# Prompt recurrence: order of the work on TensorE, VectorE and ScalarE, and PSUM banks of the transposed operands

**Profile.** How to read it: one execution, slowest core, us unless ns; L and a number is a source line. 1 busy time by engine, 2 the same in 40 slices (tenths; PEclk the granted TensorE clock), 3 DMA queues, 4 the chain that set the end, 5 groups by cost and what they waited for, 6 DMA issues and landing times.

```text
span 1641.4 us, 29432 instructions
## 1 busy us (share of the span) xinstructions
PE 1548.5 (94%) x11992; PEld 1451.3 (88%) x11992; DVE 746.3 (45%) x1235; ACT 602.5 (37%) x932; POOL 154.9 (9%) x188
## 2 busy tenths in 40 slices
PE   4999978887799999999999999899999999999999
PEld 4999977776677999999999986677789999999999
DVE  5577355654376444444323344455524444444222
ACT  4455532221242444343222253456624434442111
POOL 1000022220411000000001000153111000000000
PEclk9899989898599999999999999999979999999999
DMA  5223200002024223322323232155422233322332
GB/s 184 65 81 99 78 1 1 1 1 111 6 71 156 89 90 89 97 95 86 101 89 96 68 92 78 59 171 158 134 78 86 90 94 97 90 89 84 97 92 75
DMA packets 46275, 140.28 MB, mean 85 GB/s; under 512 B 6706, under 2 KB 16018, under 8 KB 45042
## 3 DMA queue, kind: packets, MB, share of 16 engines
q1 hardware_dynamic: 39842, 114.38, 22.7%
q0 software_dynamic: 6064, 20.60, 4.0%
q10 hardware_dynamic: 288, 4.19, 0.7%
HBM read 130.34 MB, written 7.76 MB: 84 GB/s over the span
## 4 chain that ended last, share of the span: by engine, by line
PE 89%; DVE 5%; ACT 3%; issue 1%; DMA 1%; POOL 0%; SPq 0%; DVEq 0%; ACTq 0%
PE PS L502 87%; PE PS L956 1%; DVE arena L1680 1%; DMA ptab<-in_page_table 1%; DMA arena<-in_s_gdn 1%; DVE arena L1707 0%; POOL arena L434 0%; DVE arena L1598 0%; ACT rinv L1098 0%; DVE xnl L1602 0%; DVE sqsum L1502 0%; ACT arena L1433 0%; ACT rinv L1100 0%; ACT arena L1245 0%; DVE arena L1741 0%
## 5 line engine op out<-in xcount | busy, mean ns | idle before, releaser
L502 PE MATMUL PS<-xnh,wsplit 128*128 128x260 f32 x3904 | 637.4, 285 | 6.7 <-DVE xnl L1602 4.1
L502 PEld LDWEIGHTS PS<-xnh,wsplit 128*128 128x128 f32 x3904 | 541.3, 190 | 8.5 <-issue 7.4
L502 PE MATMUL PS<-xnl,wsplit 128*128 128x260 f32 x1952 | 394.8, 284 | 0.0
L1111 ACT ACTIVATE wsplit<-wring 128x1024 fp32r<-128x1024 f32 x176 | 182.8, 1041 | 464.5 <-PE PS L502 457.9
L1544 DVE TENSOR_TENSOR wsplit<-wring,wsplit 128x1024 fp32r<-128x1024 f32 x176 | 210.9, 1200 | 246.6 <-ACT wsplit L1111 246.5
L502 PEld LDWEIGHTS PS<-xnl,wsplit 128*128 128x128 f32 x1952 | 302.5, 190 | 0.0
L502 PE MATMUL PS<-arena 128*128 128x128 f32 (+8 forms) x1424 | 229.8, 316 | 29.5 <-DVE arena L1680 5.6
L502 PEld LDWEIGHTS PS<-arena 128*128 128x128 f32 (+1 forms) x1424 | 199.7, 219 | 60.1 <-issue 21.6
L502 PE MATMUL PS<-hidh,wsplit 128*128 128x260 f32 x1408 | 226.6, 283 | 0.0
L502 PEld LDWEIGHTS PS<-hidh,wsplit 128*128 128x128 f32 x1408 | 192.9, 188 | 0.0
L502 PE MATMUL PS<-hidl,wsplit 128*128 128x260 f32 x704 | 141.3, 282 | 0.0
(11 more groups left out here) (349 smaller groups left out, 1641.9 us busy)
## 6 DMA issues: line engine op xcount, KB each, us to landing
wring<-in_w_gu SPq DMA_DIRECT2D x88, 512.0 KB, 3.5
wring<-in_w_dn SPq DMA_DIRECT2D x32, 512.0 KB, 3.5
wring<-in_w_proj SPq DMA_DIRECT2D x28, 512.0 KB, 3.6
wring<-in_w_dn SPq DMA_DIRECT2D x16, 384.0 KB, 3.1
wring<-in_w_outa SPq DMA_DIRECT2D x8, 512.0 KB, 3.6
wring<-in_w_inc SPq DMA_DIRECT2D x8, 512.0 KB, 3.6
wring<-in_w_uq SPq DMA_DIRECT2D x8, 512.0 KB, 4.7
wring<-in_w_outc SPq DMA_DIRECT2D x8, 512.0 KB, 3.9
```

Source lines behind the costliest of these rows:

```text
L502: return pe.matmul(out, lhsT, rhs, start=start, stop=stop)
L1111: act.activation(dst[:, 0:w], wring[u][:, 0:w], ACT.Copy).then_inc(s('w_hi'), 1)
```

**Timings so far.**

| what | value |
|---|---|
| time, median of 3 runs | 1647.71 us (1645.3 to 1648.59) |
| the profiled execution, its own time | 1643.05 us |
| its span in the profile | 1641.4 us |
| mean granted clock of TensorE | 0.957 of full |
| busy over the span: TensorE / VectorE / ScalarE / GpSimd | 94% / 45% / 37% / 9% |
| share of the chain that ended last: TensorE / VectorE / ScalarE | 89% / 5% / 3% |

**Task.**

```python
def gated_delta_chunked(q, k, v, g, beta, S0, chunk):
    def step(S, inp):
        ...
        cum = jnp.cumsum(gi, axis=-1)
        decay = jnp.exp(jnp.where(incl, cum[..., :, None] - cum[..., None, :], -jnp.inf))
        kb = ki * bi[..., None]
        lower = jnp.where(strict, jnp.einsum('bhid,bhjd->bhij', kb, ki) * decay, 0.0)
        rhs = jnp.concatenate([vi * bi[..., None], kb * jnp.exp(cum)[..., None]], axis=-1)
        sol = lax.linalg.triangular_solve(eye + lower, rhs, left_side=True, lower=True, unit_diagonal=True)
        u, w = sol[..., :dv], sol[..., dv:]
        v_new = u - w @ S
        attn = jnp.einsum('bhid,bhjd->bhij', qi, ki) * decay
        o = (qi * jnp.exp(cum)[..., None]) @ S + attn @ v_new
        last = cum[..., -1:]
        S = S * jnp.exp(last)[..., None] + jnp.einsum('bhjd,bhjv->bhdv', ki * jnp.exp(last - cum)[..., None], v_new)
        return S, jnp.swapaxes(o, 1, 2)

def ssd_chunked(x, dt, A, Bh, Ch, h0, chunk):
    def step(h, inp):
        ...
        seg = jnp.exp(jnp.where(incl, cum_h[..., :, None] - cum_h[..., None, :], -jnp.inf))
        scores = jnp.einsum('bihn,bjhn->bhij', ci, bi) * seg
        y = (jnp.einsum('bhij,bjhp->bihp', scores, xi)
             + jnp.einsum('bihn,bhpn->bihp', ci, h) * jnp.exp(cum)[..., None])
        last = cum[:, -1:]
        h = h * jnp.exp(last[:, 0])[..., None, None] + jnp.einsum(
            'bjhn,bjhp->bhpn', bi * jnp.exp(last - cum)[..., None], xi)
        return h, y
```

**Patch.** The head's first four decays (DeltaNet) are made, masked and exponentiated ahead of the other eight, and ScalarE's exponential of the masked decays comes ahead of that of the raw ones. VectorE takes the other eight after `lt`, four ahead of `xinvt` and four behind it, and `attnt` behind the scaled keys. The key-key and key-query products of the next chunk are issued in the tail of the present one. The transposed values go to bank 2 after the first Y products, in place of bank 7 in the head; the transposed B goes to bank 0, in place of bank 2. The second half of the inversion swaps banks 6 and 7. The scaled queries of the SSD (`ce`) release TensorE one group at a time.

```diff
--- before.py
+++ after.py
@@ -55,7 +55,7 @@
 
 
 UPDATES = [(0,), (1,), (2,), (3,), (4,), (5,), (6, 7), ()]
-INV_BANKS = ((3, 4, 5), (6, 7, 2))
+INV_BANKS = ((3, 4, 5), (7, 6, 2))
 
 FBASE = {'proj': 0, 'outa': 28, 'gu0': 36, 'dn0': 80, 'inc': 104, 'uq': 112, 'outc': 118, 'gu1': 126, 'dn1': 170}
 HBASE = {0: 0, 'outa': 8, 1: 16, 2: 24, 'outc': 32, 3: 40}
@@ -602,57 +602,66 @@
             for p in range(2):
                 pe.wait_ge(tile_taken[p], 14)
             pe.wait_ge(s('ln_ready'), R_L2 + 8)
+
+            def key_key(c):
+
+                for h in range(GH):
+                    k_ = hid[:, TK + h, c * 128:(c + 1) * 128]
+                    ins = mm(PS[:, 4, h * 128:(h + 1) * 128], k_, k_)
+                ins.then_inc(s('kk_mm'), 1)
+
+            def key_query(c):
+
+                for h in range(GH):
+                    ins = mm(PS[:, 5, h * 128:(h + 1) * 128], hid[:, TK + h, c * 128:(c + 1) * 128], hid[:, TQ + h, c * 128:(c + 1) * 128])
+                ins.then_inc(s('qk_mm'), 1)
             for c in range(NCH):
                 ts = slice(c * 128, (c + 1) * 128)
+
+                def decays(heads):
+
+                    for h in heads:
+                        ins = mm(PS[:, h // 4, (h % 4) * 128:(h % 4 + 1) * 128],
+                                 la[:, c, h:h + 1].broadcast_to([128, 128]), const('triu'))
+                    ins.then_inc(s('cumB_mm'), 1)
                 if c:
                     pe.wait_ge(s('yt_taken'), c)
-                    pe.wait_ge(s('h_ready'), c)
-                    pe.wait_ge(s('ot_taken'), c)
-                for h in range(NDEC):
-                    ins = mm(PS[:, h // 4, (h % 4) * 128:(h % 4 + 1) * 128],
-                             la[:, c, h:h + 1].broadcast_to([128, 128]), const('triu'))
-                ins.then_inc(s('cumB_mm'), 1)
+                decays(range(GH))
                 if c:
                     pe.wait_ge(s('w_ready'), c)
                 for h in range(GH):
                     ins = mm(PS[:, 3, h * 128:(h + 1) * 128], beta[:, c, h:h + 1].broadcast_to([128, 128]), ident)
                 ins.then_inc(s('betaB_mm'), 1)
-                if c:
-                    pe.wait_ge(s('x_ready'), 2 * LV * c)
-                for h in range(GH):
-                    ins = mm(PS[:, 4, h * 128:(h + 1) * 128], hid[:, TK + h, ts], hid[:, TK + h, ts])
-                ins.then_inc(s('kk_mm'), 1)
-                for h in range(GH):
-                    ins = mm(PS[:, 5, h * 128:(h + 1) * 128], hid[:, TK + h, ts], hid[:, TQ + h, ts])
-                ins.then_inc(s('qk_mm'), 1)
-                if c:
+                if c == 0:
+                    key_key(0)
+                else:
+                    pe.wait_ge(s('h_ready'), c)
+                    pe.wait_ge(s('ot_taken'), c)
+                decays(range(GH, NDEC))
+                if c == 0:
+                    key_query(0)
+                else:
                     pe.wait_ge(s('vnew_ready'), c)
                 for h in range(GH):
                     ins = pe.transpose(PS[:, 6, h * 128:(h + 1) * 128], hid[:, TK + h, ts], ident)
                 ins.then_inc(s('ktm_mm'), 1)
-                if c:
-                    pe.wait_ge(s('s_ready'), c)
-                for h in range(GH):
-                    ins = pe.transpose(PS[:, 7, h * 128:(h + 1) * 128], hid[:, TV + h, ts], ident)
-                ins.then_inc(s('vtm_mm'), 1)
-
-                pe.wait_ge(s('ecum_ready'), 2 * c + 2)
-                pe.wait_ge(s('arg_ready'), 2 * c + 2)
-                for g in range(SG):
-                    ins = mm(PS[:, 0, g * 128:(g + 1) * 128], hid[:, TB + g, ts], hid[:, TC + g, ts])
-                ins.then_inc(s('bc_mm'), 1)
-                for m in range(4):
-                    ins = pe.transpose(PS[:, 1, m * 128:(m + 1) * 128], hid[:, TX + m, ts], ident)
-                ins.then_inc(s('xtm_mm'), 1)
-                for g in range(SG):
-                    ins = pe.transpose(PS[:, 2, g * 128:(g + 1) * 128], hid[:, TB + g, ts], ident)
-                ins.then_inc(s('btm_mm'), 1)
 
                 pe.wait_ge(s('mt_ready'), (LV + 1) * c + 1)
                 pe.wait_ge(s('bm_ready'), c + 1)
                 for h in range(GH):
                     ins = mm(PS[:, 3, h * 128:(h + 1) * 128], mt[:, 0, h * 128:(h + 1) * 128], ident)
                 ins.then_inc(s('xinit_mm'), 1)
+
+                pe.wait_ge(s('ecum_ready'), 2 * c + 2)
+                pe.wait_ge(s('arg_ready'), 2 * c + 2)
+                for g in range(SG):
+                    mm(PS[:, 0, g * 128:(g + 1) * 128], hid[:, TB + g, ts], hid[:, TC + g, ts])
+                for g in range(SG):
+                    ins = pe.transpose(PS[:, 0, 256 + g * 128:384 + g * 128], hid[:, TB + g, ts], ident)
+                ins.then_inc(s('btm_mm'), 1)
+                for m in range(4):
+                    ins = pe.transpose(PS[:, 1, m * 128:(m + 1) * 128], hid[:, TX + m, ts], ident)
+                ins.then_inc(s('xtm_mm'), 1)
                 pe.wait_ge(s('xinit_ready'), c + 1)
 
 
@@ -662,18 +671,22 @@
                         n = 2 * (LV * c + l) + half
                         if l:
                             pe.wait_ge(s('x_ready'), n - 1)
-                        elif half:
-                            pe.wait_ge(s('kvs_ready'), c + 1)
-                            pe.wait_ge(s('btm_ready'), c + 1)
+                        elif half and c:
+                            pe.wait_ge(s('s_ready'), c)
                         for h in (2 * half, 2 * half + 1):
                             hs_ = slice(h * 128, (h + 1) * 128)
                             ins = mm(PS[:, by_, hs_], mt[:, l + 1, hs_], xinv[:, hs_])
                         ins.then_inc(s('y_mm'), 1)
                     if l == 0:
+                        for h in range(GH):
+                            ins = pe.transpose(PS[:, 2, h * 128:(h + 1) * 128], hid[:, TV + h, ts], ident)
+                        ins.then_inc(s('vtm_mm'), 1)
                         pe.wait_ge(s('lt_ready'), c + 1)
                         pe.wait_ge(s('attn_ready'), c + 1)
                     for half, (by_, bp, bpt) in enumerate(INV_BANKS):
                         pe.wait_ge(s('y_ready'), 2 * (LV * c + l) + half + 1)
+                        if l == 0 and half:
+                            pe.wait_ge(s('kvs_ready'), 2 * c + 2)
                         if l < LV - 1:
                             for h in (2 * half, 2 * half + 1):
                                 hs_ = slice(h * 128, (h + 1) * 128)
@@ -687,10 +700,11 @@
 
                         pe.wait_ge(s('score_ready'), c + 1)
                         pe.wait_ge(s('xdt_ready'), c + 1)
-                        pe.wait_ge(s('ce_ready'), c + 1)
                         if c == 0:
                             pe.wait_ge(s('zeroed'), 2)
                         for h in range(SH):
+                            if h % 4 == 0:
+                                pe.wait_ge(s('ce_ready'), 2 * c + h // 4 + 1)
                             o = PS[64 * (h % 2):64 * (h % 2) + 64, 0, (h // 2) * 128:(h // 2 + 1) * 128]
                             gs = slice((h % 4) * 128, (h % 4 + 1) * 128)
                             mm(o, xdt[:, h * 64:(h + 1) * 64], scoret[:, h // 4, gs], True, False)
@@ -704,17 +718,21 @@
                                      xde[:, g * 256:(g + 1) * 256])
                         ins.then_inc(s('hup_mm'), 1)
                 pe.wait_ge(s('x_ready'), 2 * LV * (c + 1))
-                pe.wait_ge(s('kvs_ready'), c + 1)
+                pe.wait_ge(s('kvs_ready'), 2 * c + 2)
                 for h in range(GH):
                     hs_ = slice(h * 128, (h + 1) * 128)
                     ins = mm(PS[:, 3, hs_], kbe[:, hs_], xinvt[:, hs_])
                 ins.then_inc(s('w_mm'), 1)
+                if c + 1 < NCH:
+                    key_key(c + 1)
                 pe.wait_ge(s('w_ready'), c + 1)
                 for h in range(GH):
                     hs_ = slice(h * 128, (h + 1) * 128)
                     mm(PS[:, 6, hs_], xinvt[:, hs_], vb[:, hs_], True, False)
                     ins = mm(PS[:, 6, hs_], wt[:, hs_], sgdn[:, hs_], False, True)
                 ins.then_inc(s('vnew_mm'), 1)
+                if c + 1 < NCH:
+                    key_query(c + 1)
                 pe.wait_ge(s('vnew_ready'), c + 1)
                 pe.wait_ge(s('qe_ready'), c + 1)
                 pe.wait_ge(s('attn_ready'), c + 1)
@@ -1246,20 +1264,19 @@
             act.preload_act_table_set(LN_EXP)
 
             for c in range(NCH):
-                act.wait_ge(s('cumB_mm'), c + 1)
+                act.wait_ge(s('arg_ready'), 2 * c + 1)
+                act.activation(dect[:, 0], arg[:, 0], ACT.Exp).then_inc(s('dect_ready'), 1)
                 if c:
                     act.wait_ge(s('s_ready'), c)
                     act.wait_ge(s('h_ready'), c)
-
                 act.activation(ecum[:, 0], PS[:, 0, :], ACT.Exp).then_inc(s('ecum_ready'), 1)
```

(51 more changed lines are left out.)

**Effect.** Change in run time: -1.1%.

The changed kernel took 1627.07 us in the median of four runs (1624.59 to 1632.40) beside 1646.51 us before (1644.95 to 1648.59, also four runs). The ratio is 0.9885, with a 95% interval from 0.9857 to 0.9914: 19.4 us less, and 14 to 23.5 us by the interval. The profiled execution took 1627.9 us, its span is 1626.2 us, 15.2 us shorter than the 1641.4 us of before.

The account below looks back on a forecast made before the run. A chain of hand-overs bounds each chunk's head: 3.8 us off, 1.0 given back, 0.4 and 0.6 gained, net 3.8 us a chunk. Four chunks save 15 us, giving 1633 us, range 1625 to 1642.

Parts of the forecast that it names:

- A chain of hand-overs, not TensorE, paces the head: Chunk's head: spreading all 12 decays, raw exponential and twelve masks precede GpSimd's triangle, which starts 8.3 us in.
- 3.8 us off the path to GpSimd's first level: Chunk's head: with four decays, four masks and one exponential first, the way takes 4.5 us, 3.8 us less.
- The first chunk was to gain about as much: First chunk: about the same net 3.8 us gain, since its masks no longer wait for ScalarE.
- The masks moved behind give back 1.0 us: Behind GpSimd's start: of eight other masks, four fit into its 1.28 us, four follow the subtraction and cost 1.0 us.
- 0.4 us for the second Y half: Second Y half, which started only at 363.89: dropping its wait for the scaled operands gives perhaps 0.4 us.
- 0.6 us for the SSD's queries released by group: SSD part of the chunk: releasing the scaled queries one group at a time gives perhaps 0.6 us.
- The key products in the tail cost nothing: Chunk's tail: the key products fall into waits for ScalarE, so they add no time.
- Nothing behind the four chunks absorbs the gain: After the four chunks: the next stages start from the last state, so the whole 15 us remains.
- The clock as the danger: TensorE's low clock lasting 8 us longer per chunk would lose 4 us in each, giving 1649 us; chance of slower 0.03.

**Why the prediction was right, and which of its steps were off.**

The measured outcome is 17 to 19 us less (1646.5 to 1627.1 us, and 1646.6 to 1629.6 us when measured again), where 15 us less was predicted, 1633 us with a range from 1625 to 1642. **The main cause is the order in the head of each chunk.** The four decays that the triangle needs are made, masked and exponentiated ahead of the other eight, so GpSimd's first level (the first of the seven masked pieces into which it cuts the triangle, and for which the inversion waits) starts 3.8 us earlier in three chunks and 3.4 us earlier in the first (8.29 us behind the first spread product in place of 11.64). With all twelve decays put first again, and nothing else undone, the kernel took 1642.7 us, and nearly the whole gain was gone. The clock is not the main cause: with TensorE's idle stretches filled in both kernels by products of the unit matrix that nobody reads, its clock did not fall in either (but for a dip in the first chunk of the kernel before), and they took 1639.3 and 1622.75 us, still 16.6 us apart. Over the four chunks of the profiles the filled kernels are 14.4 us apart; the one with all twelve decays first, filled too, lies between them, 9.4 us above the changed one and 5.0 us below the one before. So the split of the decays makes about two thirds of what is left at full clock, and the rest of the change the other third.

**A chain of hand-overs, not TensorE, paces the head: right.** TensorE had idle stretches of 0.6 to 1.3 us in the fourth chunk's head before. Unit products that filled such stretches lengthened nothing: a chunk of the changed kernel at full clock took 39.53 us with and without them.

**3.8 us off the path to GpSimd's first level: right.** From the state's update that opens the chunk it measured 8.23 to 8.24 us with all twelve first and 4.41 to 4.42 us with four first, in every chunk but the first, at either clock. **The first chunk was to gain about as much: a little less.** Its way to GpSimd's first level fell from 11.64 to 8.29 us, 3.35 us less.

**The masks moved behind give back 1.0 us: the term that was mis-sized.** It measured 1.35 us (7.93 to 9.28 us between GpSimd's start and the SSD's scores, which VectorE forms behind the first doubling step, at full clock). Four masks, 1.12 us in their row, were counted. What wasn't: TensorE's work that waits for all twelve masks moved behind them too. In the changed kernel's chain TensorE starts the products of B and C and the transposes of B and X only when the last mask is done (347.89 in the fourth chunk), and the first Y products, with which a doubling step begins, queue up behind them; it is then on the path without a pause for 4.7 us.

**0.4 us for the second Y half, 0.6 us for the SSD's queries released by group: right in size.** The kernel with all twelve first differs from the one before in these, in the banks, and in the places of `attnt`, of the key products and of the SSD's transposes. At full clock it was 0.44 us shorter up to the SSD's scores and 0.60 us ahead of the SSD's output products. The rows bear both out: TensorE comes back 5.5 us behind GpSimd's start in both, but before with the four products of the second Y half (0.11 us each) still to do; and the first output product waited for the second group's scaled queries, one operation of 0.60 us later than the first group's. No run took either wait away alone. The sum in a chunk is then 3.83 - 1.35 + 0.44 + 0.60 = 3.52 us, in place of the 3.8 predicted. Four times that is 14.1 us, and the filled profiles have 14.4, with the dip of the kernel before in them.

**The key products in the tail cost nothing: right.** The tail took 22.49 to 22.50 us with and without them. They gain little either: with them put back into the head the kernel took 1629.84 us (1628.4 to 1631.5), among the times of the changed kernel, and two of the later three chunks took what they take in the changed kernel at full clock (39.54 us). In the third they delayed a VectorE subtraction beyond the start of GpSimd's third level, and TensorE came out 1.2 us later.

**Nothing behind the four chunks absorbs the gain: right.** What follows the last update took 1246.0 us before and 1247.4 and 1246.2 us in the two profiles after.

**The clock as the danger: it didn't turn against the change.** The prediction feared that the low clock would last 8 us longer in each chunk. It lay at 0.50 for 30.7 us in the four chunks before and for 17.1 us in each of the two profiles after. In the medians the low clock costs 4.3 to 6.8 us after (1627.1 or 1629.6 against 1622.75 filled) and 5.8 to 7.3 before (1645.1 or 1646.6 against 1639.3). The gain is 19.4 and 17.1 us unfilled and 16.6 filled, so the clock adds 0.5 to 2.9 us to it, which the runs don't settle more closely; the profiles' four chunks say 1.4 to 2.2 us (16.6 and 15.8 unfilled, 14.4 filled). The prediction had no such term in its sum. Its 15 us agree with the 14.1 to 14.4 us of the order; what the measured 17 to 19 us have beyond that is the clock's part, which it had only as a danger, and what differs from run to run outside the four chunks. But a low-clock chunk of the changed kernel pays more behind GpSimd's start: 11.99 us against 9.27, since TensorE is now on the path there. The order bears on the clock too: the kernel with all twelve first left TensorE idle for 5.5 us in the head, and filling that gained 10.0 us in the medians (1642.68 against 1632.68, in two series) and 7.5 us over the four chunks (178.96 against 171.48), where the changed kernel gained 5.2. The Trainium skill, TensorE: Matmul & The Clock Gate, Part 1, says that the clock of the array is gated by how busy TensorE has been of late. The trace agrees in direction: with the idle stretches filled, the granted clock of the changed kernel stayed at 1.00 in all four chunks.

**What to carry to other kernels.**

When several operands are made together and one of them feeds the slowest chain, make that one first, and count what comes behind the rest as well: it moves too. Measure such a change at one clock: filling TensorE's idle stretches with products that nobody reads separates the order's part from the clock's, cost nothing in a chunk at full clock here, and gained 4 to 7 us by itself in the kernel before as well as after. Cut a repeated stage into parts by instructions that both kernels have, and compare part by part; the sum of a whole run hid that 3.8 us were gained and 1.35 given back, and with the key products put back a sum over four chunks (167.27 against 167.30 us) hid a delay of 1.2 us behind a shorter spell of low clock.

**What the runs showed of the hardware.**

A VectorE subtraction with both inputs in SBUF runs beside GpSimd's seven level products, which read SBUF. It took 1.74 to 1.75 us when it began 1.3 us behind GpSimd's first start, 1.63 us when it began at 1.4, 1.31 us at 1.7 and 0.75 us at 2.3, and in each of these cases ended at the same distance from GpSimd's first start: 3.04 us before (359.70 + 1.74 - 358.40), 3.03 after, 3.05 with the key products in the head. GpSimd's second level ends at 2.49 to 2.50 us, and its third, begun at 2.45, then took 1.71 us where the first two took 1.26 to 1.27. In one chunk with the key products in the head it went the other way round: the subtraction began at 2.62 us, behind the third level, which took 1.26 us and ended at 3.72, and the subtraction took 1.65 us and ended at 4.27. The masks, which read PSUM, took 1.11 to 1.13 us for four, beside GpSimd or not. So the two held each other up, and the one that came later waited. The Trainium skill, SBUF — State Buffer, section "Who interferes with whom", says that a VectorE operation with two SBUF inputs contends with a GpSimd operation that reads SBUF for ports that are locked to one of them, and that the order of issue decides who waits; the trace agrees, with the 3.04 us where GpSimd's second level was first and the 4.27 us where its third was. Here the work ahead of the subtraction was free only up to the start of GpSimd's third level: 0.9 us of further delay cost nothing in two chunks, and 1.2 us in the one where the subtraction came 0.3 us later still.

TensorE's clock fell in the kernel before with no single idle stretch above 1.3 us in that head: in the fourth chunk it went from 1.00 to 0.50 after 362, after idle stretches of 0.60, 1.30 and 1.21 us with groups of products between them. In the changed kernel it stayed at 1.00 in the fourth chunk with two idle stretches of 1.76 and 1.74 us, and fell in the third with stretches of 1.76 and 1.75 us. What decides between the two was not isolated.
